# Suffix sums of a gated linear attention prefix as two fp32r products, token work in another order, and a meta product over 128 rows

## The edit

Three parts. (1) For prefix tiles n = 4 to 15 the suffix sum is two fp32r products with an fp32r copy of the triangular matrix (`later_r`, made once by GpSimd): one with the high part of the log gates (`la_hi`, a ScalarE copy) and one with the low part (`la_lo`, a VectorE subtraction). Both lie in one buffer each, in space of earlier tiles. Tiles 0 to 3 and 16 keep fp32. (2) In the first steps the high and low token parts are made in another order: token tile 0 ahead of the loop, tile 1 in step 0, tile 2 in step 2, the clamps of the output gate in steps 1 and 2; in the later steps tokens come ahead of features on VectorE, and the turn of the gate input in steps 2 and 3 stands at k = 5 instead of 6. (3) The meta product takes all 128 rows, with rows 64 to 127 of both operands set to zero at the start.

```diff
--- before.py
+++ after.py
@@ -79,6 +79,8 @@
 
 FILL = 2
 SPLIT_STEPS = (8, 10, 12)
+PARTS_FROM = TILES + 2
+PARTS = range(PARTS_FROM, NT - 1)
 
 UNIT_STEPS = (5, 7, 9, 11, 14, 16)
 
@@ -199,8 +201,11 @@
     p_meta = [sbuf1(f"p_meta{i}", [P, 4 * META]) for i in range(2)]
     pt = [sbuf1(f"pt{i}", [P, 5, P]) for i in range(2)]
     k_t = [sbuf1(f"k_t{t}", [P, K_ALL]) for t in range(TILES)]
+    with ExitStack() as early:
+        la_hi = early.enter_context(nc.sbuf_tensor("la_hi", [P, KEYW], F32R))
+        la_lo = early.enter_context(nc.sbuf_tensor("la_lo", [P, KEYW], F32R))
     v_0 = [sbuf1(f"v_0{t}", [P, KV_HEADS * HD]) for t in range(TILES)]
-    v_m = sbuf1("v_m", [4 * META, 4 * HD])
+    v_m = sbuf1("v_m", [P, 4 * HD])
     pt_flat = [b[:, :, :].rearrange("p h q -> p (h q)") for b in pt]
     meta_cst = pt_flat[0][:, 0:4 * META + 4 * HD]
     repeat, blocks = meta_cst[EDGE_META:EDGE_META + META, 0:4 * META], meta_cst[0:4 * META, 4 * META:4 * META + 4 * HD]
@@ -231,6 +236,7 @@
         q_t = [early.enter_context(nc.sbuf_tensor(f"q_t{t}", [P, 2, 4, CHUNK], F32)) for t in range(TILES)]
     kd_hi = [sbuf1(f"kd_hi{i}", [P, KEYW], F32R) for i in range(2)]
     kd_lo = [sbuf1(f"kd_lo{i}", [P, KEYW], F32R) for i in range(2)]
+    later_r = sbuf1("later_r", [P, P], F32R)
     first.close()
 
 
@@ -306,7 +312,7 @@
     g_final_in, x_own_in = sem("g_final_in"), sem("x_own_in")
     f_first_in = [sem(f"f_first_in{i}") for i in range(2)]
     f_in, t_in = [sem(f"f_in{i}") for i in range(FEAT_SLOTS)], [sem(f"t_in{i}") for i in range(3)]
-    init, gate_w_ok = sem("init"), sem("gate_w_ok")
+    init, gate_w_ok, pad_ok, later_ok = sem("init"), sem("gate_w_ok"), sem("pad_ok"), sem("later_ok")
     x_first_ok, f_edge_in, e_hi_ok, e_lo_ok = (sem(n) for n in ("x_first_ok", "f_edge_in", "e_hi_ok", "e_lo_ok"))
     x_hi_ok, x_lo_ok, x_sq, t_hi_ok, t_lo_ok = (sem(n) for n in ("x_hi_ok", "x_lo_ok", "x_sq", "t_hi_ok", "t_lo_ok"))
     eps_ok, to_root_ok, x_v_ok, x_root = sem("eps_ok"), sem("to_root_ok"), sem("x_v_ok"), sem("x_root")
@@ -314,7 +320,7 @@
     a1_ev, q_ev, v_ev, r_ev, kz_ev = (sem(n) for n in ("a1_ev", "q_ev", "v_ev", "r_ev", "kz_ev"))
     z_hi_ok, z_lo_ok, zt_mm, zt_ok = sem("z_hi_ok"), sem("z_lo_ok"), sem("zt_mm"), sem("zt_ok")
     gate_mm, abs_ok, exp_ok, ln_ok = sem("gate_mm"), sem("abs_ok"), sem("exp_ok"), sem("ln_ok")
-    la_ok = sem("la_ok")
+    la_ok, la_hi_ok, la_lo_ok = sem("la_ok"), sem("la_hi_ok"), sem("la_lo_ok")
     suf_mm, dec_ok, carry_ok, kd_ok, kd_hi_ok = (
         sem(n) for n in ("suf_mm", "dec_ok", "carry_ok", "kd_ok", "kd_hi_ok"))
     outer_mm = sem("outer_mm")
@@ -530,7 +536,11 @@
             pool.wait_ge(x_v_ok, pi + 1)
             pool.tensor_tensor(r_x[:, pi:pi + 1], x_v[pi % 2], to_root[:, 0:1], ALU.pow).then_inc(x_root, 1)
 
-        for pi in range(TILES + 6):
+        for pi in range(TILES + 1):
+            x_roots(pi)
+        pool.wait_ge(cst_in, 16 * CONSTS)
+        pool.tensor_copy(later_r[:, :], later).then_inc(later_ok, 1)
+        for pi in range(TILES + 1, TILES + 6):
             x_roots(pi)
         pool.wait_ge(a_v_ok, 1)
         pool.tensor_tensor(a_r, a_v, to_root, ALU.pow).then_inc(a_root, 1)
@@ -677,6 +687,15 @@
             act.activation(b, b, ACT.Exp, scale=-1.0).then_inc(exp_ok, 1)
             act.wait_ge(exp_ok, n + 1)
             act.activation(b, b, ACT.Ln, bias=1.0).then_inc(ln_ok, 1)
+
+        def gate_hi(n):
+            if n not in PARTS:
+                return
+            act.wait_ge(carry_ok, n - TILES + 1)
+            act.wait_ge(suf_mm, n)
+            if n == PARTS_FROM:
+                act.wait_ge(pv_mm, 2 * TILES)
+            act.activation(la_hi[:, :], la[n % 2][:, :], ACT.Copy).then_inc(la_hi_ok, 1)
 
         def decays(n):
             act.wait_ge(suf_mm, n + 1)
@@ -820,6 +839,7 @@
         prep_hi(TILES + 2)
         decays(1)
         att_squares(1)
+        prep_tok(0)
         prep_squares(TILES + 2)
 
 
@@ -833,18 +853,22 @@
                 decays(n - 2)
             if j == 0:
                 prep_hi(n + 3)
-                prep_tok(j)
+                prep_tok(1)
                 prep_squares(n + 3)
                 continue
             if j <= FILL:
                 prep_hi(n + 3)
-            if j < 3:
-                prep_tok(j)
-            if 1 < j < PRE - 1:
+                if j == 1:
+                    prep_squares(n + 3)
+                else:
+                    prep_tok(j)
+                continue
+            if j < PRE - 1:
                 prep_squares(n + 2)
             if j > 3:
                 prep_tok(j)
-            if FILL < j < PRE - 2:
+            gate_hi(n - 1)
+            if j < PRE - 2:
                 prep_hi(n + 3)
             if j == 3:
                 prep_tok(j)
@@ -1074,6 +1098,12 @@
                     dve.wait_ge(dec_ok, n)
                     dve.tensor_scalar(carry, SUF[0:1, 0:KEYW], TAU, None, ALU.mult).then_inc(carry_ok, 1)
 
+        def gate_lo(n):
+            if n not in PARTS:
+                return
+            dve.wait_ge(la_hi_ok, n - PARTS_FROM + 1)
+            dve.tensor_tensor(la_lo[:, :], la[n % 2][:, :], la_hi[:, :].bitcast(F32), ALU.subtract).then_inc(la_lo_ok, 1)
+
         def decayed_k(n):
             dve.wait_ge(dec_ok, n + 1)
             dve.wait_ge(kz_ev, n + 1)
@@ -1164,6 +1194,9 @@
             dve.memset(z_s[i][:, :], 0.0).then_inc(init, 1)
         dve.wait_ge(init, 2)
         for i in range(2):
+            dve.memset(pt[i][4 * META:P, 4, :], 0.0)
+        dve.memset(v_m[4 * META:P, :], 0.0).then_inc(pad_ok, 1)
+        for i in range(2):
             dve.memset(z_s[i][:, RANK:RANK + 1], 1.0)
             e = dve.memset(z_s[i][:, Z_HI2 + RANK:Z_HI2 + RANK + 1], 1.0)
         e.then_inc(init, 1)
@@ -1206,7 +1239,7 @@
         dve.tensor_scalar(qg_t[1][:, :, :], B[6][:, P:3 * P].rearrange("p (g q) -> p g q", g=2), DK ** -0.5, None,
                           ALU.mult)
 
-        dve.tensor_tensor(v_m[:, :].rearrange("p (b g d) -> p b g d", b=2, g=2),
+        dve.tensor_tensor(v_m[0:4 * META, :].rearrange("p (b g d) -> p b g d", b=2, g=2),
                           B[6][0:4 * META, 3 * P:4 * P].rearrange("p (b d) -> p b d", b=2).unsqueeze(2).broadcast_to(
                               [4 * META, 2, 2, HD]),
                           blocks.rearrange("p (b g d) -> p b g d", b=2, g=2), ALU.mult).then_inc(ta_ev, 1)
@@ -1240,32 +1273,43 @@
         attended(1)
         decayed_k(1)
         prep_lo(TILES + 2)
-        for t in range(TILES):
-            sigmoid_0(t)
+        tok_lo(0)
 
 
         extra = {4: att_scale, 7: sigmoid_2}
         for j in range(PRE):
             n = j + TILES
             parts_z(n)
-            if j >= 1:
-                log_gate(n - 1)
-
-                if j <= FILL:
-                    turned_z(n)
-                    if j == 2:
-                        decayed_k(n - 2)
-                        att_mean()
-                    prep_lo(n + 3)
-            if j > 2:
-                decayed_k(n - 2)
-            if j > FILL or j == 0:
+            if j == 0:
+                prep_lo(n + 3)
                 turned_z(n)
-            if j == 0 or FILL < j < PRE - 2:
+                tok_lo(1)
+                continue
+            log_gate(n - 1)
+            if j <= FILL:
+                turned_z(n)
+                if j == 2:
+                    att_mean()
+                    decayed_k(n - 2)
                 prep_lo(n + 3)
+                if j == 2:
+                    tok_lo(j)
+                sigmoid_0(j - 1)
+                continue
+            decayed_k(n - 2)
+            if j < PRE - 1:
+                turned_z(n)
+            if j > 3:
+                tok_lo(j)
+            gate_lo(n - 1)
+            if j == PRE - 1:
+                turned_z(n)
             if j in extra:
                 extra[j]()
-            tok_lo(j)
+            if j < PRE - 2:
+                prep_lo(n + 3)
+            if j == 3:
+                tok_lo(j)
             if j in SPLIT_STEPS:
                 split()
         decayed_k(NT - 2)
@@ -1591,10 +1635,11 @@
             pe.wait_ge(v0_ok, 1)
             if i == 0:
                 pe.wait_ge(q_t_ok, TILES)
+                pe.wait_ge(pad_ok, 1)
             elif c == 0:
                 pe.wait_ge(att_ok, t)
             p = pt[i % 2]
-            pe.matmul(ATT[:, c * 4 * HD:(c + 1) * 4 * HD], p[0:4 * META, 4, :], v_m[:, :], start=True, stop=False)
+            pe.matmul(ATT[:, c * 4 * HD:(c + 1) * 4 * HD], p[:, 4, :], v_m[:, :], start=True, stop=False)
             values = kv[t][:, P:2 * P] if c else v_0[t][:, :]
             for a in range(4):
                 o = (4 * c + a) * HD
@@ -1633,6 +1678,13 @@
                 e.then_inc(suf_mm, 1)
                 return
             pe.wait_ge(dec_ok, n)
+            if n in PARTS:
+                pe.wait_ge(la_lo_ok, n - PARTS_FROM + 1)
+                if n == PARTS_FROM:
+                    pe.wait_ge(later_ok, 1)
```

(5 more changed lines are left out.)

## What the kernel has to compute

```python
# group A of the heads: gated linear attention, chunks of 64 frames
G = cumsum(log_a, within chunk)            # log_a = log_sigmoid(z_g @ w_gate + b) / 16
k_dec = k * exp(G_tot - G)                 # decay to the end of the chunk: a suffix sum of log_a
dS = einsum('bnthk,bnthv->bnhkv', k_dec, v)
S = a_chunk * S + dS                       # over all earlier chunks
o = einsum('bnthk,bnhkv->bnthv', q, S)
# group B: sliding-window attention of 2 chunks; 16 meta tokens always visible
out = einsum(p[..., :n_win], v_window) + einsum(p[..., n_win:], v_meta)
# both -> RMSNorms -> w_out, residual -> SwiGLU FFN, residual -> RMSNorm
```

## Baseline

| | before |
|---|---|
| time, median of 3 (us) | 400.03 (399.66 to 405.32) |
| profiled execution: its time / its span (us) | 401.74 / 399.8 |
| spans of the 8 cores (us) | 396.7 to 399.8 |
| granted clock, mean by core | 0.995 to 0.998 |
| TensorE busy in the span | 386.4 us, 97% |
| VectorE / ScalarE busy | 276.5 us, 69% / 255.9 us, 64% |
| HBM read | 71.40 MB, 181 GB/s over the span |
| share of the chain that ended last: TensorE / DMA / VectorE / ScalarE | 83% / 8% / 2% / 2% |

### One profiled run, no edit

One profiled execution on the slowest core, in us unless ns is written; L12 is line 12 of the kernel. 1 busy time (PEld: TensorE's weight loads), 2 busy tenths in 40 slices (PEclk: granted clock), 3 DMA queues, 4 the chain that ended last, 5 costly groups with the idle time before them and its releaser, 6 DMA issues.

```text
span 399.8 us, 7150 instructions; the slowest of 8 cores (396.7 to 399.8 us)
## 1 busy us (share of the span) xinstructions
PE 386.4 (97%) x2731; PEld 353.3 (88%) x2731; DVE 276.5 (69%) x503; ACT 255.9 (64%) x487; POOL 19.9 (5%) x43
## 2 busy tenths in 40 slices
PE   4999999999999999999999999999999999999994
PEld 3886887798999999999689999999999998888883
DVE  2647975479888988888776877766767675644335
ACT  4768859798888788576555876647465656443214
POOL 0011000023111111000000000000000000000000
PEclk9999999999999999999999999999999999999998
DMA  7999950078755564115935567664646395966002
GB/s 181 320 290 279 330 188 0 2 259 228 252 182 187 181 209 141 54 50 164 313 109 158 170 215 245 213 211 175 221 139 203 131 299 206 261 211 209 2 2 105
DMA packets 21746, 72.92 MB, mean 182 GB/s; under 512 B 2416, under 2 KB 3408, under 8 KB 21712
## 3 DMA queue, kind: packets, MB, share of 16 engines
q1 hardware_dynamic: 21424, 72.07, 56.3%
q10 hardware_dynamic: 288, 0.39, 0.3%
HBM read 71.40 MB, written 1.05 MB: 181 GB/s over the span
## 4 chain that ended last, share of the span: by engine, by line
PE 83%; DMA 8%; DVE 2%; ACT 2%; SPq 2%; issue 1%; POOL 0%; ACTq 0%; DVEq 0%
PE bank L1890 10%; PE bank L1889 10%; PE bank L1891 10%; PE bank L1937 5%; PE bank L1938 5%; PE bank L1936 5%; PE bank L1466 4%; PE bank L1468 4%; PE bank L1467 4%; DMA raw_t<-own_tok 4%; PE bank L1660 3%; PE bank L1662 3%; PE bank L1661 3%; DMA raw<-w_in 3%; DMA raw<-w_out 2%; PE bank L1517 2%
## 5 line engine op out<-in xcount | busy, mean ns | idle before, releaser
L995 DVE SCALAR_TENSOR_TENSOR wl<-raw,gains,wh 128x512 fp32r<-128x512 f32 (+1 forms) x127 | 91.9, 780 | 17.0 <-ACT wh L605 16.9
L605 ACT ACTIVATE wh<-raw,gains 128x512 fp32r<-128x512 f32 (+1 forms) x127 | 85.2, 739 | 20.6 <-DMA raw<-w_gu 9.9
L1889 PE MATMUL bank<-ht_hi,wh 128*128 128x256 f32 x352 | 97.6, 277 | 0.1
L1890 PE MATMUL bank<-ht_lo,wh 128*128 128x256 f32 x352 | 97.4, 277 | 0.0
L1891 PE MATMUL bank<-ht_hi,wl 128*128 128x256 f32 x352 | 97.4, 277 | 0.0
L1889 PEld LDWEIGHTS bank<-ht_hi,wh 128*128 128x128 f32 x352 | 66.1, 188 | 0.5 <-issue 0.5
L1890 PEld LDWEIGHTS bank<-ht_lo,wh 128*128 128x128 f32 x352 | 66.1, 188 | 0.0
L1891 PEld LDWEIGHTS bank<-ht_hi,wl 128*128 128x128 f32 x352 | 66.1, 188 | 0.0
L993 DVE TENSOR_TENSOR wl<-raw,wh 128x1024 fp32r<-128x1024 f32 x22 | 26.7, 1224 | 20.7 <-ACT wh L603 20.7
L603 ACT ACTIVATE wh<-raw 128x1024 fp32r<-128x1024 f32 x22 | 23.1, 1060 | 26.5 <-PE bank L1938 17.7
L1466 PE MATMUL bank<-kz_hi,p_hi 128*128 128x272 f32 x120 | 36.1, 301 | 0.1
(11 more groups left out here) (244 smaller groups left out, 786.8 us busy)
## 6 DMA issues: line engine op xcount, KB each, us to landing
raw<-w_gu SPq DMA_DIRECT2D x44, 512.0 KB, 4.8
raw<-w_down SPq DMA_DIRECT2D x22, 512.0 KB, 4.7
raw_t<-pre_tok SPq DMA_DIRECT2D x16, 512.0 KB, 4.5
raw_f<-pre_feat SPq DMA_DIRECT2D x15, 512.0 KB, 6.3
raw<-w_in SPq DMA_DIRECT2D x14, 512.0 KB, 9.1
raw<-w_out SPq DMA_DIRECT2D x8, 512.0 KB, 4.9
home<-w_in SPq DMA_DIRECT2D x4, 512.0 KB, 12.2
home<-w_kz SPq DMA_DIRECT2D x4, 272.0 KB, 10.5
```

The lines of the kernel that those rows point to most:

```text
L605: e = act.activation(hi[:, o:o + w], src[:, o:o + w], ACT.Copy, scale=g)
L995: e = dve.scalar_tensor_tensor(out=lo[:, c], in0=src[:, c], scalar=g, in1=hi[:, c].bitcast(F32), op0=ALU.mult, op1=ALU.subtract)
L1889: pe.matmul(out, w_hi, hi, start=k == 0 and m % 2 == 0, stop=False)
L1890: pe.matmul(out, w_hi, lo, start=False, stop=False)
```

## Timing with the edit

The edit cost 2.2% of the run time.

The changed kernel is slower: 1.0219 times the kernel before, 95% interval 1.0187 to 1.0250. It took 407.57, 408.28 and 410.98 us against a median of 400.13 us before; three more of its runs, at 428 to 429 us with some cores at a clock of 0.92, are left out of the ratio. The profiled execution took 408.28 us, its slowest core spans 406.5 us (399.8 before).

The account below looks back on a forecast made before the run. TensorE was taken to bound the kernel in the fifteen prefix steps, at full clock. Gains of 2.3 (suffix sums), 0.5 (first steps) and 0.4 (meta product), less 0.2 for lateness, took 400.0 to 397.0 us, range 395.6 to 399.4.

Parts of the forecast that it names:

- The operands of the new product are made a step or more ahead: Prefix steps: added ScalarE copy and VectorE subtraction, 0.35 to 0.4 us each, run early enough; lateness costs 0.2 us in all.
- The first steps gain 0.5 us: Start of the prefix loop: reordering removes 0.5 us of TensorE's 0.53 us wait for VectorE before the first outer product.
- A suffix sum falls from 0.43 to 0.24 us, twelve times: Prefix tiles 4 to 15: two fp32r products replace the fp32 product, 12 x 0.19 = 2.3 us less.
- The meta product gains 0.4 us: Four meta products, 0.63 us each against 0.43 over 128 rows: half the difference counted, 0.1 each, 0.4 us in all.
- The strongest way to the other side: Prefix loop: VectorE, 94% busy, makes twelve steps grow 0.4 us each, about 404 us; slower by over 2% given 0.03.
- The sum, 3.0 us: Whole kernel: 2.3 + 0.5 + 0.4 - 0.2 = 3.0 us less, carried to the end.

## Review

### Why the prediction was wrong

The forecast was 397.0 us, 3 us less; the change made the kernel 2.2% slower (2.0% when measured again). The step of the prediction that failed is the one that let the operands of the new product be made a step or more ahead and allowed 0.2 us for their lateness: they came too late in eleven of twelve steps. The cause of the slowdown is the place of two operations in in-order queues:

1. **The low part of the log gates stands behind a token subtraction on VectorE.** It makes TensorE wait 5.1 us in eleven steps, 2.0 us of it in the last, and stretches the period of a prefix step from 6.52 to 6.76 us. With that single swap undone (low part first, the same work) the period was 6.21 us and the kernel took 1.0024 of the time before, against 1.0202 and 1.0219 for the changed kernel (measured where the FFN had its full clock). In a kernel that has the squares mended already, placing both gate parts early took the ratio from 1.0111 to 0.9927, 1.84% or 7.7 us of 419 us. It is the larger cause.
2. **The squares of token tile 6 stand one step earlier on ScalarE, ahead of the exponentials of the gates,** and their load lands late (8.50 us from 80.82 us on). ScalarE stands 3.18 us, TensorE 2.65 us, and then the granted clock is 0.53 for the 3 us from 92 us on. With the squares alone put back this wait was gone and showed up nowhere else, and the ratio was 1.0111; from the kernel with the low part already first to the kernel with both repairs the ratio fell from 1.0024 to 0.9927, some 4 us, of which about 1 us is the wait of the last step for the low part.

With both mended the kernel took 0.9927 of the time before. Point by point:

- *The operands of the new product are made a step or more ahead; 0.2 us allowed for lateness.* This is the step that failed. VectorE's step `j` runs while TensorE is in its step `j+1`: it includes the turned gate input, for which it waits until the middle of TensorE's next projection. What stands behind that in VectorE's queue, as the low part does, can't be begun more than about 1.2 us ahead of its use (106.71 to 107.93 us), not a step ahead; with the low part first it was begun at 129.36 us for a product at 130.58 us. In the trace the turned gate input comes at 106.50 us, the token subtraction takes until 107.85, the low part until 108.26, and the product starts at 108.41, 0.48 us later than it could behind the gate product at 107.81. With the low part first no step but the last waited for it. I read busy shares where the question was who stands ahead of whom.
- *The first steps gain 0.5 us, as the wait ahead of the first outer product goes.* That wait did go: suffix sum to outer product was 1.13 us, 93.53 to 94.66, and is 0.49 us, 95.02 to 95.51. But the same edit moved the squares ahead of their data, which I didn't check: the diff calls them for tile `n + 3` in step 1, and before it was tile `n + 2` in step 2, the same tile one step earlier. With the squares put back the term was near its size: the loop reached suffix sum 4 in 20.7 to 20.8 us on cores with a full clock, where it took 21.1 to 21.2 us. Its reason was misread, though. What stood just ahead of the small VectorE operation before were the decayed keys (93.07 to 94.44 us, with VectorE idle shortly before them), not a token subtraction; the change makes it ahead of them, at 93.21 us.
- *A suffix sum falls from 0.43 to 0.24 us, twelve times.* The direction held, the size was too small: with no wait the step takes 6.21 us for 6.52, so 0.31 us each and not 0.19. The two products are 0.24 us from the first to the product behind them (121.64 to 121.88 us with both repairs). The rest lies in the 24 outer products behind it. They follow each other at 0.118 us in all twelve steps of the kernel before and at 0.113 us, behind the first few, in ten of twelve with both repairs (in the other two the granted clock was lower), which makes 24 x 0.0047 = 0.11 us. That the fp32 product ahead of them causes it is a guess; in the changed kernel, without fp32 there, five steps have 0.118 as well, and those are its longer ones.
- *The meta product gains 0.4 us.* The way was right, the size too small: from the start of the product ahead of it to the first product behind the group are 1.73 us where it was 2.12, 0.39 us for each of four. 0.2 of it are the product itself (0.63 to 0.43 us), the other 0.2 its two borders, ahead (0.55 to 0.46) and behind. The Trainium skill, TensorEngine Tiling (Array Packing), Tiling Modes, says that changing the tiling mode drains TensorE, and lists 64 and 128 rows as different modes; the shorter borders agree with that. 0.3 us came back as a wait ahead of the scores. With the meta product alone changed, its stage took 1.0 us less on all eight cores, while the kernel's time measured 0.9983 (0.9962 to 1.0004), too little to be told from nothing.
- *The strongest way to the other side: VectorE can't take 0.4 us more per step, and every step grows.* The symptom was right, steps grew in just the place named, but the reason wasn't capacity: with both repairs VectorE was busy 9.72 of 10 us and no step grew. Yet capacity isn't free. With the fp32r sums alone in the kernel before, parts early but features still ahead of tokens on VectorE, the kernel measured 1.0017 (0.9997 to 1.0038): the steps around the weight splits grew to 6.9 to 7.1 us. So the reordering of tokens and features in the change is likely needed for the gain; no run changed it alone.
- *The sum, 3.0 us.* With both repairs the kernel gained 0.73%, 3.1 us of 419, but that this meets the forecast is partly luck. Two terms were larger than forecast: on two cores with a full clock the loop took 93.3 and 93.4 us to suffix sum 16, for 96.7 to 96.8 us before, and the attention stage was 1.0 us shorter. On the slowest core, at a granted clock of 0.81 from 89 to 104 us, the loop took 94.9 us, so some 1.5 us went back.

How much of the second cause is the lower clock can be read from the changed kernel's two traces. Of their sixteen cores the nine that idled longest from 88 to 100 us were granted 0.79 from 92 to 100 us, the seven others 1.00. From the first projection of the loop to suffix sum 4, a core that idled 2.2 us in all and kept the full clock took 22.9 us, and one that idled 2.3 us and was granted 0.79 took 24.3 us. So about 1.3 us is the clock, by estimate, and the rest, 2.1 to 4.2 us by core, is waiting. The clock of 0.81 on the other chip is something else: two cores of the kernel with both repairs had it all the way from 89.2 to 104.3 us, with waits of 0.3 us in all, while the slowest core of the changed kernel had 0.53 from 92 to 95 us and 0.90 from 95 to 98 us.

What stays open: why some cores keep their clock after a wait and others lose it, and what the kernel with both repairs takes on a chip with full clock in the FFN, where it was not run.

### What to carry to other kernels

Before adding an operation to an in-order queue, list what stands ahead of it there and what each of those waits for; an operation behind one that waits for the consumer's own progress is not ahead of the consumer, however much idle time the engine has. When a diff moves a reader of loaded data to an earlier step, follow its buffer back to the operation that frees it: the 0.4 us gained by the reordering were worth less than one load that had not landed. And a stage that is 90% busy on its helper engines can still take new work, but only in the order in which its consumers ask.

### What the runs showed of the hardware

- A wait of 2 to 3 us of TensorE can be followed by a stretch of lower granted clock, and need not be. Behind 2.65 us of waiting it was 0.53 from 92 to 95 us, and projection products follow there at 0.23 us where they do at 0.125 us otherwise: that is the level of 1.2 GHz instead of 2.4. The 2.02 us wait for the last of the new sums came on all eight cores of three traces, and the clock fell on seven of these 24 (0.69 from 176 to 180 us on one), while on seventeen it stayed at 1.00. Where it fell, the step to the next sum took 7.56 to 7.72 us instead of 5.99 to 6.04. The Trainium skill, TensorE: Matmul & The Clock Gate, Part 1, says that the throttled state is the default and activity releases it; the slow stretches behind a wait agree, while the seventeen cores idled as long and kept the full clock.
- fp32r products of 256 columns run at two spacings at a full clock, 0.118 and 0.113 us. A group of 24 keeps 0.118 us throughout or settles at 0.113 us within its first four.
- An fp32 product of 64 rows and 256 columns, with zeros for the other 64 rows, took 0.43 us to the next product instead of 0.63 us, and 0.2 us less at its two borders, in a stream of products over 128 rows.
- Chips differ: on one the kernel before takes 418.97 us, on another 401.14 us. The first granted mostly 0.87 to 0.92 in windows of the FFN to the kernels with one or both repairs, where the changed kernel was granted 1.00 on another.
